# Two groups of sample attention in work at once, and prompt compression with its operands exchanged

## The edit

Four things differ.

- The sample attention has two score buffers, SS2[0] and SS2[1]. TensorE computes the scores of group tau+1 before it transposes the probabilities of group tau; VectorE shifts the scores of tau+1 while TensorE multiplies the probabilities of tau with the values; the cached keys of tau+2 are transposed after that product.
- In the prompt compression the operands are exchanged: the 16 token columns are stationary and the 128 columns of the weight block are moved. The result has 16 partitions; VectorE copies it to `crow` and TensorE turns it back with two transposes.
- The twelve banks of cached keys of group 0 are all evicted by ScalarE, three before its exponential of the sample's compressed scores and nine after it; VectorE takes none.
- The two exponentials of the compressed branches change places on ScalarE.

The diff, without the declarations of four semaphores:

```diff
--- before.py
+++ after.py
@@ -250,10 +250,11 @@
         PTs = attn[:, 1536:2560].rearrange("p (i n) -> p i n", i=2)
         ScP = attn[:, 2560:2816].rearrange("p (t n) -> p t n", t=2)
         PTc = attn[:, 2816:3072].rearrange("p (t n) -> p t n", t=2)
-        SS = attn[:, 0:1632]
+        SS2 = (attn[:, 0:1632], work[:, 12288:13920])
         PT = attn[:, 1632:1632 + 1920].rearrange("p (k n) -> p k n", k=15)
         ropet = attn[:, 0:512].rearrange("p (k n) -> p k n", k=4)
         praw = attn[:, 1024:1056].rearrange("p (k n) -> p k n", k=2)
+        crow = attn[0:16, 512:768].rearrange("p (k n) -> p k n", k=2)
         ckt = attn[:, 1056:1584]
         rank = work[:, 13312:15624].rearrange("p (k t j i) -> p k t j i", k=2, t=4, j=17)
         gtmp = work[:, 15624:15816].rearrange("p (t h b) -> p t h b", t=4, b=3)
@@ -498,10 +503,10 @@
 
         def j_keys(tau):
 
-            return J_SEL + 12 * tau + 4 * max(tau - 1, 0)
+            return J_SEL + 16 * (tau - 1)
 
         def j_probs(tau):
-            return J_SEL + 12 * min(tau + 2, 4) + 4 * tau
+            return J_SEL + 12 * min(tau + 1, 3) + 4 * tau
 
         def pages(n):
 
@@ -740,11 +745,20 @@
                     if (j + 8 + q) % 2 == 0:
                         take(j + 8 + q, TW[:, tau % 2, q // 2, q % 2, :])
 
+            def take_key0(g):
+                a.wait_ge(s_key0_turned, g + 1)
+                i, q = g // 4, g % 4
+                dst = TS[:, 0, i, q // 2, 512 * (q % 2):512 * (q % 2) + 512] if i < 2 else TW[:, 0, q // 2, q % 2, :]
+                a.activation(dst, ps[:, 4 + g % 3, :], ACT.Copy).then_inc(s_key0_taken, 1)
+
+            a.wait_ge(s_cscore_shift, 1)
+            a.activation(ScP, ScP, ACT.Exp, scale=SCALE).then_inc(s_cscore_exp, 1)
+            for g in range(3):
+                take_key0(g)
             a.wait_ge(s_sc_shift, 1)
             a.activation(PcG, PcG, ACT.Exp, scale=SCALE).then_inc(s_sc_exp, 1)
-            a.wait_ge(s_cscore_shift, 1)
-            a.activation(ScP, ScP, ACT.Exp, scale=SCALE).then_inc(s_cscore_exp, 1)
-            take_keys(0)
+            for g in range(3, 12):
+                take_key0(g)
 
             for i in range(34):
                 if i < 32:
@@ -764,17 +778,24 @@
 
             a.wait_ge(s_pv_done, 32)
 
-            for tau in range(4):
-                if tau < 3:
-                    take_keys(tau + 1)
+            def exps(tau):
+                SS = SS2[tau % 2]
                 a.wait_ge(s_snegmax, tau + 1)
                 for k, (lo, hi) in enumerate(((0, 1056), (1056, 1600))):
                     a.activation(SS[:, lo:hi], SS[:, lo:hi], ACT.Exp, bias=small[:, 38 + k:39 + k], scale=SCALE,
                                  accum_out=small[:, 40 + k:41 + k]).then_inc(s_sexp_ready, 1)
+
+            exps(0)
+            take_keys(1)
+            for tau in range(4):
                 if tau:
                     a.wait_ge(s_group_pv, tau)
                 take(j_probs(tau), PT[:, 0:4, :])
                 take(j_probs(tau) + 2, PT[:, 8:12, :])
+                if tau < 3:
+                    exps(tau + 1)
+                if tau < 2:
+                    take_keys(tau + 2)
             norm(1)
             for i in range(1, TILES_F):
                 ffn_hi(i)
@@ -1071,9 +1092,12 @@
                 ins = v.tensor_copy(vP[0:m, t, 256:512], proj[0:m, t, 2304:2560])
             ins.then_inc(s_vp_ready, 1)
             v.wait_ge(s_pcmp_done, 1)
-            v.tensor_scalar(praw[:, 0], ps[:, 6, 0:16], peb[:, 0:1], None, ALU.add)
-            v.tensor_scalar(praw[:, 1], ps[:, 6, 16:32], peb[:, 1:2], None, ALU.add).then_inc(s_craw_ready, 1)
+            v.tensor_copy(crow, ps[0:16, 6, 0:256].rearrange("p (k n) -> p k n", k=2)).then_inc(s_crow_ready, 1)
             for i in range(12):
+                if i == 8:
+                    v.wait_ge(s_crow_turned, 1)
+                    v.tensor_scalar(praw[:, 0], ps[:, 7, 0:16], peb[:, 0:1], None, ALU.add)
+                    v.tensor_scalar(praw[:, 1], ps[:, 7, 16:32], peb[:, 1:2], None, ALU.add).then_inc(s_craw_ready, 1)
                 v.wait_ge(s_qk_prompt, i + 1)
                 if i < 8:
                     gp, r = i // 4, i % 4
@@ -1217,7 +1240,8 @@
                     v.tensor_copy(oT[:, c, 128 * t:128 * t + 128], ps[:, 5 + (u // 2) % 2, 0:128]).then_inc(s_o_taken, 1)
                 select(i)
 
-            for tau in range(4):
+            def shift(tau):
+                SS = SS2[tau % 2]
                 nm_ = C("newmask").rearrange("p (t n) -> p t n", t=4)[:, tau]
                 v.wait_ge(s_group_scores, tau + 1)
                 v.tensor_tensor(SS[:, 0:1024].rearrange("p (j n) -> p j n", j=16),
@@ -1231,8 +1255,11 @@
                 v.tensor_reduce(small[:, 36:37], SS[:, 0:1056], AX, ALU.max)
                 link(v.tensor_reduce(small[:, 37:38], SS[:, 1056:1600], AX, ALU.max))
                 v.tensor_scalar_mul(small[:, 38:40], small[:, 36:38], -SCALE).then_inc(s_snegmax, 1)
-                if tau < 3:
-                    take_keys(tau + 1)
+
+            shift(0)
+            take_keys(1)
+            for tau in range(4):
+                SS = SS2[tau % 2]
                 v.wait_ge(s_sexp_ready, 2 * (tau + 1))
                 link(v.reciprocal(small[:, 42:44], small[:, 40:42]))
                 link(v.tensor_tensor(small[:, 42:44], small[:, 42:44], grow[:, tau, 1:3], ALU.mult))
@@ -1242,8 +1269,12 @@
                     v.wait_ge(s_group_pv, tau)
                 take(j_probs(tau) + 1, PT[:, 4:8, :])
                 take(j_probs(tau) + 3, PT[0:32, 12:15, :])
+                if tau < 3:
+                    shift(tau + 1)
                 v.wait_ge(s_group_pv, tau + 1)
                 v.tensor_copy(osb, ps[:, 7, 0:128]).then_inc(s_osb_ready, 1)
+                if tau < 2:
+                    take_keys(tau + 2)
                 v.wait_ge(s_osb_turned, tau + 1)
                 for g2 in range(2):
                     for gp in range(2):
@@ -1666,7 +1697,7 @@
             for kv in range(2):
                 src = Ttail[:, kv, :].rearrange("p (n l) -> p n l", l=32)
                 for l in range(32):
-                    ins = mm(ps[:, 6, 16 * kv:16 * kv + 16], wbd[:, kv, l, :], src[:, :, l], l, 32)
+                    ins = mm(ps[0:16, 6, 128 * kv:128 * kv + 128], src[:, :, l], wbd[:, kv, l, :], l, 32)
             ins.then_inc(s_pcmp_done, 1)
 
             cols = [128 * i for i in range(8)] + [1536, 1664, 2048, 2176]
@@ -1676,6 +1707,9 @@
             pe.wait_ge(s_gate_exp, 3)
             for i, c0 in enumerate(cols):
                 if i == 8:
+                    pe.wait_ge(s_crow_ready, 1)
+                    pe.transpose(ps[:, 7, 0:16], crow[:, 0], ident[0:16, 0:16])
+                    pe.transpose(ps[:, 7, 16:32], crow[:, 1], ident[0:16, 0:16]).then_inc(s_crow_turned, 1)
                     pe.wait_ge(s_rope_done, 6)
                 if i >= 6:
                     pe.wait_ge(s_qk_prompt, i - 5)
@@ -1727,8 +1761,21 @@
                     pe.sem_inc(s_pe_read, 1)
 
             pe.wait_ge(s_kv_stored, 1)
-            turn_keys(0)
-            copied()
+            for g in range(12):
+                i, q = g // 4, g % 4
+                if q == 0:
+                    wait_tile(pe, tile_k[0] + i)
+                if g >= 3:
+                    pe.wait_ge(s_key0_taken, g - 2)
+                for j in range(4):
+                    page, gp = (4 * (q % 2) + j, q // 2) if i < 2 else (4 * (q // 2) + j, q % 2)
+                    ins = pe.transpose(ps[:, 4 + g % 3, 128 * j:128 * j + 128],
+                                       pages(tile_k[0] + i)[:, page, 128 * gp:128 * gp + 128], ident)
+                ins.then_inc(s_key0_turned, 1)
+                if q == 3:
+                    pe.wait_ge(s_key0_turned, g + 1)
+                    pe.sem_inc(s_pe_read, 1)
+            pe.wait_ge(s_key0_taken, 12)
             pe.wait_ge(s_cprob_ready, 1)
             for t in range(2):
                 ins = pe.transpose(ps[:, 5, 128 * t:128 * t + 128], ScP[:, t, :], ident)
@@ -1785,9 +1832,9 @@
                 pe.wait_ge(s_osb_ready, tau + 1)
                 pe.transpose(ps[:, 7, 128:256], osb, ident).then_inc(s_osb_turned, 1)
 
-            for tau in range(4):
-                copied()
+            def scores(tau):
                 if tau:
+                    copied()
                     pe.wait_ge(s_snegmax, tau)
                 for part in range(5):
                     for b2 in range(2):
@@ -1809,19 +1856,21 @@
                             ins.then_inc(s_seq_scores, 1)
                 pe.wait_ge(s_seq_scores, 2 * tau + 2)
                 pe.sem_inc(s_group_scores, 1)
-                if tau:
-                    turn_out(tau - 1)
+
+            scores(0)
+            turn_keys(1)
+            for tau in range(4):
                 if tau < 3:
-                    turn_keys(tau + 1)
+                    scores(tau + 1)
                 pe.wait_ge(s_group_probs, tau + 1)
```

(12 more changed lines are left out.)

## The computation

```python
def _compress(rows, w, pe):
    b, tk = rows.shape[0], rows.shape[1]
    nc = tk // CMP_BLOCK
    blocks = rows[:, :nc * CMP_BLOCK].reshape(b, nc, CMP_BLOCK, KV_HEADS, HEAD_DIM) + pe[None, None, :, None, :]
    return jnp.einsum('bnlgd,lde->bnge', blocks, w)
...
        s = jnp.einsum('bqgrd,bqgkd->bqgrk', qg, ks, preferred_element_type=jnp.float32) * scale
        p_s = _masked_softmax(s, smask)
        o_s = jnp.einsum('bqgrk,bqgkd->bqgrd', p_s.astype(vs.dtype), vs)
...
        s = jnp.einsum('bqgrd,bkgd->bqgrk', qg, kw, preferred_element_type=jnp.float32) * scale
        p_w = _masked_softmax(s, wmask[None, :, None, None, :])
        o_w = jnp.einsum('bqgrk,bkgd->bqgrd', p_w.astype(vw.dtype), vw)
        g = gb.reshape(b, qb_len, KV_HEADS, HEADS_PER_KV, N_BRANCH)
        o = g[..., 0:1] * o_c + g[..., 1:2] * o_s + g[..., 2:3] * o_w
```

## Baseline

| | us |
|---|---|
| median of 3 runs | 2223.86 (2223.49 to 2227.34) |
| profiled execution, its own time | 2225.4 |
| its span in the trace | 2223.4 |
| TensorE busy | 2026.3 (91%) |
| VectorE busy | 1528.4 (69%) |
| ScalarE busy | 1177.2 (53%) |
| mean granted TensorE clock | 0.938 |

### Profiler output for the unedited kernel

The page is one execution under the profiler, slowest core; times in us unless marked ns, Lnnn a source line. Parts: engine busy times, 40 slices in busy tenths (PEclk is TensorE's granted clock), DMA queues, the critical chain, the costliest instruction groups (busy, mean ns, idle before and its releaser), DMA issues.

```text
span 2223.4 us, 31101 instructions
## 1 busy us (share of the span) xinstructions
PE 2026.3 (91%) x10715; PEld 1607.1 (72%) x10715; DVE 1528.4 (69%) x2045; ACT 1177.2 (53%) x1332; POOL 15.0 (1%) x26
## 2 busy tenths in 40 slices
PE   5988899999668999979869999999999999999994
PEld 3655534755556999978848888888888888788883
DVE  6666520377444444455559899898989899898984
ACT  4555300134213333333247787777777787787771
POOL 0000000100000000000000000000000000000000
PEclk9999999558889999989969999999999999999996
DMA  9887713210585645534309999999999999999970
GB/s 303 289 281 272 263 60 97 71 55 1 153 233 227 232 160 169 171 104 146 134 27 352 347 355 358 343 343 349 344 349 354 344 351 354 352 339 351 340 277 23
DMA packets 262792, 537.66 MB, mean 242 GB/s; under 512 B 14876, under 2 KB 56068, under 8 KB 262438
## 3 DMA queue, kind: packets, MB, share of 16 engines
q1 hardware_dynamic: 258514, 520.34, 66.8%
q0 software_dynamic: 1984, 13.45, 1.7%
q10 hardware_dynamic: 2196, 2.61, 0.4%
HBM read 533.32 MB, written 11.35 MB: 245 GB/s over the span
## 4 chain that ended last, share of the span: by engine, by line
PE 82%; DVE 7%; issue 3%; ACT 3%; DMA 1%; SPq 1%; DVEq 0%; ACTq 0%; POOL 0%; PEldq 0%
PE ps L1508 15%; PE ps L2076 14%; PE ps L2041 9%; PE ps L2043 9%; PE ps L2042 9%; PE ps L1882 5%; PE ps L1884 5%; PE ps L1883 5%; PE ps L1989 1%; PE ps L1777 1%; DMA ring<-in_w_ada 1%; DVE alo L885 1%; PE ps L2025 1%; SPq L530 1%; PE ps L1723 1%
## 5 line engine op out<-in xcount | busy, mean ns | idle before, releaser
L1450 DVE TENSOR_TENSOR wlo<-ring,whi 128x1024 fp32r<-128x1024 f32 x672 | 796.8, 1220 | 84.6 <-ACT whi L836 59.0
L836 ACT ACTIVATE whi<-ring 128x1024 fp32r<-128x1024 f32 x672 | 706.6, 1061 | 211.0 <-PE ps L2043 130.8
L2041 PE MATMUL ps<-whi,XTh 128*128 128x512 f32 x896 | 355.2, 396 | 4.4 <-DVE wlo L1450 4.4
L2043 PE MATMUL ps<-whi,XTl 128*128 128x512 f32 x896 | 350.5, 391 | 0.0
L2042 PE MATMUL ps<-wlo,XTh 128*128 128x512 f32 x896 | 350.2, 391 | 0.0
L2041 PEld LDWEIGHTS ps<-whi,XTh 128*128 128x128 f32 x896 | 168.8, 188 | 37.5 <-issue 4.8
L2043 PEld LDWEIGHTS ps<-whi,XTl 128*128 128x128 f32 x896 | 168.8, 188 | 36.5
L2042 PEld LDWEIGHTS ps<-wlo,XTh 128*128 128x128 f32 x896 | 169.0, 189 | 32.0
L1269 DVE TENSOR_TENSOR flo<-ring,fhi 128x2048 fp32r<-128x2048 f32 x42 | 96.2, 2291 | 137.6 <-ACT fhi L642 137.6
L642 ACT ACTIVATE fhi<-ring 128x2048 fp32r<-128x2048 f32 x42 | 80.4, 1914 | 174.3 <-PE ps L1884 174.3
L885 DVE TENSOR_TENSOR alo<-ring,ahi 128x2048 fp32r<-128x2048 f32 x48 | 109.4, 2281 | 63.8 <-ACT ahi L635 63.6
(11 more groups left out here) (334 smaller groups left out, 3130.2 us busy)
## 6 DMA issues: line engine op xcount, KB each, us to landing
ring<-in_w_moe_gu SPq DMA_DIRECT2D x224, 1024.0 KB, 6.4
ring<-in_w_moe_down SPq DMA_DIRECT2D x112, 1024.0 KB, 7.2
ring<-in_w_ada SPq DMA_DIRECT2D x48, 1024.0 KB, 9.1
ring<-in_w_ff_gu SPq DMA_DIRECT2D x28, 1024.0 KB, 5.3
ring<-in_cache_cmp_kv SPq DMA_DIRECT2D x128, 128.0 KB, 2.7
ring<-in_cache_sel_kv SPq DMA_DIRECT2D x128, 128.0 KB, 2.3
ring<-in_w_ff_down SPq DMA_DIRECT2D x14, 1024.0 KB, 5.0
ring<-in_w_conv_in SPq DMA_DIRECT2D x12, 1024.0 KB, 5.1
```

The source lines that it names most:

```text
L836: a.activation(whi[:, i % SPLIT, c0:c0 + HALF], ring[:, (T_MOE + i) % RING, c0:c0 + HALF], ACT.Copy).then_inc(s_split_hi, 1)
L1450: v.tensor_tensor(wlo[:, i % SPLIT, c0:c0 + HALF], ring[:, (T_MOE + i) % RING, c0:c0 + HALF], whi[:, i % SPLIT, c0:c0 + HALF].bitcast(F32) ...
L2041: pe.matmul(out, XTh[:, kc, :], hi, start=kc == 0, stop=False)
L2043: ins = pe.matmul(out, XTl[:, kc, :], hi, start=False, stop=kc == 7)
```

## Measured

Faster: a run takes 1.2% less time than it did.

| | before, us | after, us |
|---|---|---|
| median | 2223.68 (4 runs, 2223.27 to 2227.34) | 2195.99 (4 runs, 2193.90 to 2205.64) |
| profiled execution, its span | 2223.4 | 2194.5 |
| TensorE busy | 2026.3 | 2010.9 |
| mean granted clock | 0.938 | 0.946 |

The ratio of the two is 0.988 (95% interval 0.985 to 0.9911): the change makes the kernel about 28 us faster.

The account below looks back on a forecast made before the run. The prediction held that every touched stage lies on the path that sets the end, the trunk being serial and later stages TensorE's, so savings pass nearly whole: 17 - 2 + 4 + 4 + 3 = 26 us, giving 2198 us, range 2184 to 2211.

Parts of the forecast that it names:

- the condition on the clock: Prompt compression: the 4 us saving holds if the clock stays at 2.4 GHz; falling to half clock costs 12 us more.
- the sample attention: Sample attention: a group takes 21.5 us instead of 26.5; three such periods and a shorter end give 17 us.
- the compression: Prompt compression: 64 products of 128 moved columns take 16.6 us instead of 20.7, saving 4 us.
- The transposes behind it: Transposes behind the prompt compression, 10.2 us before: they save another 4 us.
- the first keys: First keys: their last eviction, behind VectorE's softmax before, should end about 3 us earlier with ScalarE alone.
- the ring's loads: Sample attention: loads must deliver a group in 21.5 us, rising from 192 to about 240 GB/s; 2 us allowed as loss.

## Review

### Why the prediction was right, and which of its terms were off

Forecast were 2198 us (2184 to 2211) and a faster kernel; measured were 2196.0. The direction and the condition on the clock were right; the total came out so close partly by luck, since its two largest terms were off in opposite directions: the sample attention gave 9.8 us less than forecast, the compression 6.4 us more.

**The cause of the gain.** Over half of it is TensorE's clock in the prompt compression and behind it. Moving 16 columns per product, the old compression began at full clock and was at 0.50 (1.2 GHz) about 3 us later, while the profile showed TensorE 100% busy; it took 24.5 us, and the clock was still at half through the 36 transposes behind it. Moving 128 columns, it keeps 1.00 (2.4 GHz) and takes 14.1 us, and the transposes end 3.8 us sooner. With this part alone put back the kernel took 2211.0 us, 15 more than the 2196.0 of the changed one. That it is what is moved and not the smaller stationary operand was shown by a run with 128 moved columns and the full 128x128 stationary block: clock 1.00 throughout, 14.5 us. Not shown is how much of it is the number of the columns and how much their spacing: the 16 lie 32 elements apart, the 128 side by side. At equal clock the exchange would cost time, by an estimate: between 391 and 394 us of the old trace, still at full clock, 32 short records ran in 3 us, 94 ns each, so all 128 would have taken 12.0 us against 14.1. By this it pays through the clock alone. The Trainium skill's page "TensorE: Matmul & The Clock Gate", Part 1, says that the default state is the throttled one and that activity releases it, with half and full rate as the two states; the traces agree on both levels (0.50 and 1.00 in the windows), but activity in the sense of the profile's busy time did not keep the full one here: TensorE was 100% busy from 391 to 415 us, and the clock fell at 394. The measurement decides.

**The term for the compression (4 us forecast, 10.4 measured).** The direction and the condition, that the clock stays up, were right. The size was wrong because the old duration, 20.7 us, was read from a chain of waits that began at the edge of its window, 394.9 us; the first product had started at 390.95. Of the miss of 6.4 us, 3.8 are this, and 2.5 are the new products, priced at 130 ns a record from 128-column products of the prompt attention and measured at 110 ns.

**The transposes behind it (4 us forecast, 3.8 measured)** and **the first keys, evicted by ScalarE alone (3 us forecast, 4.4 measured)** came out in order and size. The latter is the stretch of group 0's cached keys and the compressed probabilities together, 15.3 to 11.0 us: ScalarE evicts while VectorE is in its softmax. It takes 9.7 to 11.0 us in all six traces with ScalarE evicting alone and 15.1 and 15.3 in the two without; no run put this part back by itself, so what the changed order of ScalarE's exponentials adds isn't separated.

**The sample attention (17 less 2 us forecast, 5.2 measured to the first residual).** This is the step that failed. The forecast took 21.5 us for each period, from the first mask of one group to that of the next, and 2 us for the ring's loads. The engines did better, 20.0 and 18.6 us for the first two periods against 26.5 before. The loads did much worse: the third period took 29.9 us, since the keys of the last group were late (TensorE waited 2.7 and 5.3 us for its two tiles of pages and 1.0 for the window's keys), and at the end the output weights were (2.6 us). With the old single score buffer put back, the kernel took 2203.3 us, 7 more than the changed one, a difference within the spread of the two; in the traces the stretch from first mask to first residual took 102.4 us with it, as before, and 97.2 without. The forecast had judged the loads by bytes (from 192 to 240 GB/s). The limit was SyncE's instruction stream: for each pair of sequences it reads 16 page numbers from a table into registers, at about 0.54 us each, and issues 36 transfers. The keys of the last group and the values of the one before it held its queue from 567.8 to 597.4 us, 29.5 us, about the length of the late period (29.9). The queue had no pause from 559.8 to 612 us. With constant page numbers, and the same transfers and bytes, the attention from first mask to last output shrank from 87.3 to 75.5 us; with one transfer per eight pages it shrank to 73.5, all periods were 20.2 or 18.6 us, and the kernel took 2178.3 us. The old kernel gained only 3.4 us in this stretch from the latter edit: its loads had been nearly hidden behind the waits that the second buffer removed. So the waits on the engines turned into a wait on the issue of loads, which took about three quarters of what was there to gain (5.2 of 21.7 us were kept, 16.5 lay in the loads).

The split within the 16.5 us is shown for 12.0 of them (97.2 to 85.2 us from first mask to first residual, without the register reads; one run). How the rest divides between the issue of the transfers and their landing isn't settled, since the single transfer changes both, and so does the place of the pages in memory.

**What was not forecast.** The code ahead of the compression ended 5.4 us sooner in the changed trace; as nothing there is changed and the eight traces spread over 6.5 us at that point, this is no effect of the change. Nor are the 2.0 us that the code behind the first residual took longer. The stretches between, which the change touches or may touch, add up to 25.6 us in the two traces. The medians of the runs with one part put back (15 and 7 us, with the first keys' 4.4 us beside them) add up to 26, near the measured 28, but each is uncertain by several us.

### What to carry to other kernels

In a stretch of short products look at the granted clock before the count of instructions: a profile that says 100% busy can be at half clock, and exchanging the operands so that many columns are moved can pay even where it is the costlier form at equal clock. Before pipelining a stage deeper, add up what the queue that loads it must do in one new, shorter period, in instructions and register reads as well as in bytes; here the 16 reads for each pair of sequences ate most of what was lost. Whether they can be made earlier, or on another engine, no run tried. Take a duration from a window that begins before the thing measured.

### What the runs showed of the hardware

- The clock fell about 3 us after the start of the products with 16 moved columns: 1.00 in the window from 393 to 394 us, 0.53 from 394 to 395, with the first such product at 390.95; TensorE was busy all the time.
- After the long compression the clock fell all the same in the short products behind it: products of 32 and 48 moved columns ran from 407.1 us and two of 256 from 408.4, the clock was 1.00 until 408.5 us, 0.59 from 408.5 to 409 and 0.50 from 409 on, and the scores with 8 moved columns, from 409.3 us, ran at half. In both kernels it was 1.00 when the prompt attention began (427.2 us after, 452.4 before) and 0.50 within 4 us, through most of that stage; it took 104.3 us against 104.9, so the gain in clock was not handed on.
- One read of a page number into a register took SyncE's queue about 0.54 us (two pieces of 0.27 and 0.15 us and the gaps between them), longer than the 0.43 to 0.44 us that most issues of a 128 KB transfer with a constant address took.
